# TensorE's written-out input projection becomes a hardware loop of four passes

### What is the reference?

```python
def trunk_layer(x, mod, lp, layer_idx, h0, ctx_k, ctx_v, rope):
    sh1, sc1, g1, sh2, sc2, g2 = jnp.split(mod, 6, axis=-1)
    h = rmsnorm(x, lp['g_pre1']) * (1 + sc1) + sh1
    t, k, v, h_fin = token_mixer(h, lp, layer_idx, h0, ctx_k, ctx_v, rope)
    x = x + g1 * rmsnorm(t, lp['g_post1'])
    h = rmsnorm(x, lp['g_pre2']) * (1 + sc2) + sh2
    f = expert_choice_ffn(h, lp['w_router'], lp['w_e_gate'], lp['w_e_up'], lp['w_e_down'])
    x = x + g2 * rmsnorm(f, lp['g_post2'])
    return x, k, v, h_fin

def token_mixer(h, lp, layer_idx, h0, ctx_k, ctx_v, rope):
    proj = h @ lp['w_in']                      # 2048 -> 9216 columns
    xr, gr, q, k, v, gates = jnp.split(proj, SPLITS, axis=-1)
    ...
```

### Which lines change?

The Python loop over the four groups, which wrote out four copies of the body, becomes a hardware loop on TensorE: the body stands once, `g` is a register, and the semaphore values that depend on `g` are computed from it. The values of `n` and `half`, the matmuls and the order of the work stay. The programs of the other engines are not changed.

```diff
             pe.wait_ge(S["const_set"], 2)
-            for g in range(4):
+            with pe.Fori(0, 4) as g:
                 for n in range(8):
                     unit_wait(pe, Q_IN + g * 2 + n // 4, n % 4)
                     for half in range(2):
                         wait(pe, "in_taken", (g * 8 + n) * 2 + half - 1)
                         last = unit_piece(n % 4, half, range(KT), 5 + half)
                         last.then_inc(*((S["in_a_done"], 1) if half == 0 else (halves_used, 2)))
                 sum_mod(g)
             pe.sem_inc(phase, 1)
```

### What does the profiler show before the change?

One profiled execution on the slowest core, in us unless ns is written; L12 is line 12 of the kernel. 1 busy time (PEld: TensorE's weight loads), 2 busy tenths in 40 slices (PEclk: granted clock), 3 DMA queues, 4 the chain that ended last, 5 costly groups with the idle time before them and its releaser, 6 DMA issues.

```text
span 2856.2 us, 42890 instructions
## 1 busy us (share of the span) xinstructions
PE 2795.2 (98%) x15938; PEld 2461.8 (86%) x15938; DVE 2107.1 (74%) x1918; ACT 1498.7 (52%) x1480; POOL 296.7 (10%) x358
## 2 busy tenths in 40 slices
PE   7999999999999999999999996999999999999998
PEld 5689999999999999999998775888888888888886
DVE  2339778796777777763343577888888888888888
ACT  4411111115556656542233455777777777777776
POOL 1000000002111111100000001110110101100100
PEclk9999999999999999999999997999999999999999
DMA  9877777664344443364344766999999999999997
GB/s 370 309 270 251 225 257 247 222 229 139 123 123 123 123 123 114 96 214 124 119 138 133 277 224 261 365 395 394 394 397 391 397 392 397 391 390 387 391 395 296
DMA packets 301758, 757.36 MB, mean 265 GB/s; under 512 B 20584, under 2 KB 184976, under 8 KB 237344
## 3 DMA queue, kind: packets, MB, share of 16 engines
q1 hardware_dynamic: 277280, 650.01, 62.0%
q0 software_dynamic: 23456, 100.72, 10.9%
q10 hardware_dynamic: 928, 5.33, 0.5%
HBM read 700.61 MB, written 55.37 MB: 265 GB/s over the span
## 4 chain that ended last, share of the span: by engine, by line
PE 92%; DVE 4%; DMA 2%; issue 1%; ACT 1%; SPq 0%; DVEq 0%; ACTq 0%; POOL 0%; POOLq 0%
PE ps L533 17%; PE ps L535 16%; PE ps L534 16%; PE ps L2357 10%; PE ps L2358 10%; PE ps L2359 10%; PE ps L2487 3%; PE ps L2489 3%; PE ps L2488 3%; PE ps L2214 2%; PE ps L2425 1%; DMA raw<-in_w_mod 1%; DVE rsd L1782 1%; PE ps L2226 1%; PE ps L2237 1%
## 5 line engine op out<-in xcount | busy, mean ns | idle before, releaser
L458 DVE TENSOR_TENSOR we_lo<-raw,we_hi 128x2048 fp32r<-128x2048 f32 x384 | 877.3, 2289 | 114.1 <-ACT we_hi L453 113.9
L453 ACT ACTIVATE we_hi<-raw 128x2048 fp32r<-128x2048 f32 x384 | 736.5, 1918 | 261.5 <-PE ps L535 261.5
L2357 PE MATMUL ps<-hi,w_lo 128*128 128x320 f32 x2048 | 642.4, 314 | 0.0
L2358 PE MATMUL ps<-lo,w_hi 128*128 128x320 f32 x2048 | 632.7, 309 | 0.0
L2359 PE MATMUL ps<-hi,w_hi 128*128 128x320 f32 x2048 | 632.6, 309 | 0.0
L412 DVE TENSOR_TENSOR w_lo<-raw,w_hi 128x2048 fp32r<-128x2048 f32 x115 | 263.5, 2291 | 209.7 <-ACT w_hi L402 207.4
L533 PE MATMUL ps<-we_hi,xs_lo 128*128 128x512 f32 x1024 | 399.6, 390 | 0.1
L534 PE MATMUL ps<-we_lo,xs_hi 128*128 128x512 f32 x1024 | 399.4, 390 | 0.0
L535 PE MATMUL ps<-we_hi,xs_hi 128*128 128x512 f32 x1024 | 399.3, 390 | 0.0
L2357 PEld LDWEIGHTS ps<-hi,w_lo 128*128 128x128 f32 x2048 | 384.5, 188 | 11.1 <-issue 9.6
L2358 PEld LDWEIGHTS ps<-lo,w_hi 128*128 128x128 f32 x2048 | 384.7, 188 | 0.0
(11 more groups left out here) (433 smaller groups left out, 3830.3 us busy)
## 6 DMA issues: line engine op xcount, KB each, us to landing
raw<-in_w_e_gate SPq DMA_DIRECT2D x128, 1024.0 KB, 7.5
raw<-in_w_e_up SPq DMA_DIRECT2D x128, 1024.0 KB, 7.3
raw<-in_w_e_down SPq DMA_DIRECT2D x128, 1024.0 KB, 11.5
raw<-in_w_in SPq DMA_DIRECT2D x144, 512.0 KB, 6.2
mod_raw<-in_w_mod SPq DMA_DIRECT2D x64, 1024.0 KB, 5.7
raw<-in_w_mod SPq DMA_DIRECT2D x64, 512.0 KB, 7.5
raw<-in_w_o SPq DMA_DIRECT2D x64, 512.0 KB, 4.9
d_proj<-stage POOLq DMA_DIRECT2D x32, 320.0 KB, 6.5
```

The costliest lines, as they stand in the source:

```text
L453: act.activation(we_hi[:, k % NEH, :], raw_slot(k), ACT.Copy).then_inc(hi_ready, 2)
L458: TTn(we_lo[:, k % NEH, :], raw_slot(k), we_hi[:, k % NEH, :].bitcast(F32), ALU.subtract).then_inc(lo_ready, 2)
L2357: pe.matmul(out, wl, hi[:, k, ms], start=(k % 16 == 0), stop=False)
L2358: pe.matmul(out, wh, lo[:, k, ms], start=False, stop=False)
```

### What were the times without the change?

| what | value |
|---|---|
| median of 3 runs | 2857.77 us |
| profiled execution, its own time | 2857.77 us |
| its span | 2856.2 us |
| mean granted TensorE clock | 0.992 |
| TensorE matmul busy | 2795.2 us (98%) |
| weight load busy | 2461.8 us (86%) |
| VectorE busy | 2107.1 us (74%) |
| ScalarE busy | 1498.7 us (52%) |
| GpSimd busy | 296.7 us (10%) |
| instructions in the span | 42890 |
| instruction queues q8 and q14 | 1.08 MB and 0.23 MB |

### Did it help?

The edit cost 0.54% of the run time.

The kernel with the hardware loop takes 2874.71 us (median of 5 runs, 2873.83 to 2875.45); the kernel before took 2859.13 us beside it (5 runs, 2857.31 to 2860.83). The ratio is 1.0054, 95% interval 1.004 to 1.0069: 15.6 us slower. The profiled execution took 2875.51 us, with a span of 2873.9 us against 2856.2 us before.

What follows compares the result with a forecast made beforehand. TensorE was taken to bound the input projection. From 2857.77 us, three jumps (0.06 us), register waits (0.6 to 1.1 us) and shorter text (0 us) gave a forecast of 2858.3 us, between 2856.2 and 2862.0.

Steps and rivals of the forecast that it cites:

- TensorE sets the pace, so only its own starts count: Input projection, 308 to 422 us: TensorE busy all 114.00 us, so the end moves only if its matmuls start later or earlier.
- A jump costs 0.02 us, as in the expert loop: Three jumps back in the input projection's loop: about 0.02 us each, 0.06 us together, priced from the expert loop.
- Shorter program text is worth 0 us: Input projection: about three quarters of its instructions leave the program text, none leave what is executed; worth 0 us.
- Waits on registers cost 0.14 us once or twice a pass: Input projection's four passes: TensorE waits on register values, at most 0.14 us each, 0.6 to 1.1 us in all.
- The strongest way to the slower side, bubbles at each half block, 2867 us: Input projection: each of 64 half units pays 0.14 us as TensorE's queue runs dry, 9 us; chance of slower 0.08.
- The jumps stand behind the slow sum of the modulation, which would hide them: Input projection, end of each pass: the three jumps, 0.06 us together, stand behind the modulation's slow sum.

### Why was the prediction wrong?

**The main cause.** The forecast was 2858.3 us, between 2856.2 and 2862.0; the kernel took 2874.71 us, 15.6 us more than the kernel before beside it (ratio 1.0054). The three jumps back of the new loop cost 16.6 us in the profiled execution. At each jump TensorE stood still for about 3.6 us because the start of the loop's body had to be fetched again. Behind each it ran at the 1.2 GHz level for some microseconds. Idle time was 10.9 us in all and the slower clock 5.7 us. Two transfers of instructions start at each jump, and TensorE's next matmul starts 2.0 to 2.3 us after the later one has ended. The same loop made of inner passes of half the length has seven jumps; its instruction queue (q8) moves nothing between 320 and 640 us, and it took 2857.65 us, no different from the kernel before beside it (2857.86 us).

**TensorE sets the pace, so only its own starts count: right.** The stage's TensorE is busy for 114.00 of 114 us before. Every microsecond of stall came through to the end: the excess of 16.6 us in the stage is in the 17.7 us of the longer span.

**A jump costs 0.02 us, as in the expert loop: wrong, and this step decided.** The measurement was right (67.41 us across a jump, 67.39 us without one), but it was carried from a loop of another length. In the trace a pass of the expert loop is 624 matmuls with their weight loads and 110 other rows of TensorE, and a pass of the new loop 784 and 30. The expert loop's program stays in the engine: in the kernel before the instruction queue moves nothing from 1900 to 2500 us. The new body doesn't stay. With the expert loop lengthened from two experts a pass to four and nothing else changed, its two jumps cost 6.4 and 4.9 us in the profiled execution, and the kernel took 2865.25 us (median) instead of 2857.86. So neither the stage nor the kind of work decides, but whether the body is still held when the jump comes.

**Shorter program text is worth 0 us: wrong too.** It was taken that less text changes nothing in the fetching of instructions. The instruction queue moved 24 blocks in the stage before and 33 after. Written out, the program is fetched once and ahead of its use; a loop that doesn't fit is fetched in every pass, and at the jump too late.

From the kernel before this could have been sized, as an estimate. Its 24 transfers of 16 KB for the 3136 matmuls of the stage are one for some 131 matmuls with their weight loads. Counting each other row as half a matmul, the new body is about 6.1 blocks, roughly 100 KB, and the expert body about 5.2 blocks. If both loops have the same room, the limit lies between a body of about 5.2 blocks, which stayed, and one of 6.1, which didn't; it was not narrowed further. Within the input projection alone it lies between half of 6.1 and 6.1, and within the expert loop between 5.2 and about twice that. The Trainium skill, "Runtime: NRT & Kernel Launch", section "Instruction fetch mechanics", says that instructions are streamed in blocks of 16 KiB and that a taken branch to a target outside the current window of two such blocks forces a fetch before execution goes on. The transfers of 16 KB and the stalls of this trace agree; the free jumps of the expert loop, whose body is an estimated 5.2 blocks, don't agree with a window of two. The same section gives TensorE's store as 128 KiB; here a body estimated at 100 KB was fetched again in each pass although it is below that figure. The measured pair decides.

**Waits on registers cost 0.14 us once or twice a pass: not seen here.** The new loop's first pass has them all and keeps TensorE busy for 114.00 of 114 us. The loop of half the length has them as well and was no slower than before.

**The strongest way to the slower side, bubbles at each half block, 2867 us:** the direction was named but by a mechanism that doesn't occur. With two groups in one pass the same waits stayed and only one jump was left; the kernel took 2861.48 us, 3.6 us over the one before, with one stall of 2.48 us at the jump and a lower clock behind it.

**The jumps stand behind the slow sum of the modulation, which would hide them: wrong.** The sum of 1.92 us was too short: two transfers of instructions start at each of the three jumps, and the later one ended 1.3 to 1.6 us after the sum. With the sum moved ahead of the last block, so that plain matmuls stood at the jump, the stall there was 2.0 to 2.45 us instead of 3.6, and the clock stayed up there. But the moved sum itself waited 2.4 us in each pass for the modulation, and the kernel took 2877.99 us.

**What stays open.** The traces show in part why one stall costs 2.5 us of idle time and another 3.6. At all nine jumps that stalled, the first matmul starts 1.7 to 2.3 us after the end of the transfer that began at the jump. With the change two transfers start within 0.3 us of each other and the later one takes 2.1 to 2.4 us; with two groups in one pass there is one, of 0.96 us. With the lengthened expert loop there is one of 1.1 us, but it starts 0.2 to 0.3 us after the last matmul has ended, where the others start before. Not shown are what the 1.7 to 2.3 us consist of, why the change has two transfers at the jump, and how long the longest body is that stays.

### What carries over to other kernels?

Before a written-out stage becomes a hardware loop, size its body in instructions and compare it with loops of the same engine whose jumps are free and during which the instruction queue moves nothing. If the body is longer, shorten the pass (here halving it made seven jumps free) rather than the number of jumps. A cost per jump may be carried over only from a body that is at least as long, and a stall behind a jump is to be looked for in the weight loads' "issue" and in the instruction queue, not in the releaser that the timeline names.

### What did the runs show of the hardware?

- A loop that stays in the engine leaves the instruction queue (q8) idle: no transfer from 320 to 640 us with the body of half the length. One that doesn't is fetched in every pass: 33 transfers over four passes, more than the 24 of the written-out code.
- A jump back at which a transfer of instructions began left TensorE idle for 2.0 to 3.7 us in the input projection (three times with the change, once with the body of two groups, three times with the sum moved) and for 3.1 and 3.2 us in the lengthened expert loop. TensorE's first matmul started 1.7 to 2.3 us after that transfer had ended.
- With idle times of 3.6 us the granted clock fell from 1.00 to 0.50, and behind the first 12 matmuls started in 3.2 us instead of 23. Over the three jumps this added half as much again to the idle time, 5.7 us to 10.9 us. One idle time of 2.48 us brought the clock down too (mean 0.61 in the window from 430 to 433 us); two of 1.32 and 1.13 us, 3.3 us apart, left it at 1.00.
